# Feed-forward stages in two passes over the tokens, with the gate and up products taken by blocks, seven products for eight

## The chip, the cores and the metric

The kernel runs on one core of one Trainium2 chip. The metric is the device time of one execution in microseconds (us), given as the median of the runs. TensorE does the matrix products, VectorE (DVE), ScalarE (ACT) and GpSimd (POOL) the elementwise work, and the SyncE queue (SP) issues nearly all transfers.

## The reference, cut to what matters

One layer of an encoder over 1088 tokens (1024 of a prompt, 64 of a sample) of 1024 features, in float32. Two of its stages are the same feed-forward network with different weights, one ahead of the attention stage and one behind it:

```
def swiglu_ffn(x, g, w_in, w_out):
    h = rms_norm(x, g)
    gate, up = jnp.split(h @ w_in, 2, axis=-1)     # w_in: 1024 x 5632
    return (jax.nn.silu(gate) * up) @ w_out        # w_out: 2816 x 1024

x = x + 0.5 * swiglu_ffn(x, *ffn1)
... attention of two kinds, gates, projections ("mix" and "merge") ...
x = x + 0.5 * swiglu_ffn(x, *ffn2)
x = x + per_layer_embedding(x, pe, *ple)
```

## The kernel before

Everything lies transposed: features on the 128 partitions, tokens along the free dimension. `x`, and the normed operand `h`, are 8 tiles of 128 features by 1088 tokens. Each float32 product is made of three TensorE products in the one-pass format (fp32r): every operand is split into a rounded part `_hi` and a remainder `_lo`, and `three` (L518) adds up hi·hi, hi·lo and lo·hi in PSUM. Weights arrive as units of 128x1024 (512 KB) in a ring of three buffers; ACT rounds a unit (`split_hi`, L478) and DVE takes the remainder (`split_lo`, L483).

The tokens are cut into three chunks of 364, 364 and 360 (`CH`). The 2816 hidden features are 22 tiles, taken two at a time in 11 groups (`FF_GROUPS`). For a group, `group_hidden` makes two gate tiles and two up tiles: each is a unit, 3 chunks by 8 steps of the contraction by 3 products, 288 matmuls for the group. `group_output` multiplies the two hidden tiles by their 256 rows of `w_out` into all 8 tiles of `x`: 144 matmuls. So a group is 432 matmuls, a stage 4752, and the two stages 9504, of 363 columns in the mean.

PSUM has 8 banks; six turn in a ring (`BANKS`), each product chunk is an event `e` in one of them. `free_bank` lets TensorE start event e when DVE has freed event e-6. DVE multiplies gate and up by the norm's 1/rms (`read_scaled`, L1138), ACT takes the sigmoid (L892), DVE multiplies (L1160, L1168), ACT and DVE split the result (L858, L1144), and DVE adds the output chunks to `x` (`add_out`, L1177). The hidden tiles of a group have two buffers (`hid`), so that TensorE makes the hidden products of group g+1 before the output products of group g. The loop over groups has 5 iterations of two groups on each engine (`Fori`).

The norm enters late: h is x times the gain, and the sum of squares is needed only when the first PSUM chunk is read (`stats`, `roots`, `inverse` L1129). At the end of a stage, ACT and DVE make the next stage's `h_hi`, `h_lo` (`norm_hi`, `norm_lo` L1115) while the output is added up, and POOL adds the squares (`norm_sums`, L1471). POOL has no work in a stage's groups. The order on each engine is the program's; SP's queue loads each unit when its ring buffer is free (`load_unit`).

## Time and profile before

| what | value |
|---|---|
| median of 3 runs | 2633.47 us (2633.35 to 2634.78) |
| the profiled execution | 2638.77 us, its span 2637.1 us |
| TensorE busy | 2601.9 us, 99% of the span |
| DVE, ACT, POOL busy | 1335.8, 722.6 and 115.7 us |
| matmuls | 15684 |
| mean granted TensorE clock | 0.994 |

The profile is one execution, 5.3 us above the median. A busy time counts instructions that are pipelined into each other, so the starts of successive matmuls, not their durations, tell what one costs. Line numbers are those of the kernel above.

### The profile page before, as it was taken

To read this page: it belongs to the slowest core of one execution; us is meant where nothing else is said; L and a number is where in the kernel's file an instruction comes from. 1 tells how busy PE (TensorE), PEld (TensorE's weight loads), DVE (VectorE), ACT (ScalarE), POOL (GpSimd) and SP (SyncE) were. 2 spreads that over 40 slices of the span, in tenths; PEclk is the share of its full clock that TensorE was granted. 3 is DMA by queue.
4 is the path that set the end of the run, shared out by engine and by line. 5 is a ranking of instruction groups with operands and counts; after the bars stand their busy time and mean duration, and the time that the engine had idled before them with its cause. 6 is when DMAs were issued, how large, how long until landed. Compare 5 with 4: busy or idle time off the path is not lost.

```text
span 2637.1 us, 39357 instructions
## 1 busy us (share of the span) xinstructions
PE 2601.9 (99%) x15684; PEld 2450.6 (93%) x15684; DVE 1335.8 (51%) x2581; ACT 722.6 (27%) x1398; POOL 115.7 (4%) x156
## 2 busy tenths in 40 slices
PE   9999999999999899999999999999999999999999
PEld 9999999999998788777779989899999999999999
DVE  6444444444457675555433434554454444445664
ACT  5111111111124576555421111421111111111331
POOL 0000000000003000111100000300000000000210
PEclk9999999999999999999999999999999999999999
DMA  4111111111113211221131111111111111111112
GB/s 149 43 44 45 43 47 42 48 41 49 41 49 127 64 37 33 67 71 45 43 108 41 43 45 42 40 41 42 48 41 48 41 48 41 49 41 48 57 41 92
DMA packets 41677, 140.09 MB, mean 53 GB/s; under 512 B 5728, under 2 KB 8200, under 8 KB 41376
## 3 DMA queue, kind: packets, MB, share of 16 engines
q1 hardware_dynamic: 40944, 137.23, 16.5%
q8 instruction: 142, 2.33, 0.4%
q10 hardware_dynamic: 560, 0.28, 0.0%
q14 instruction: 31, 0.25, 0.0%
HBM read 122.91 MB, written 16.15 MB: 53 GB/s over the span
## 4 chain that ended last, share of the span: by engine, by line
PE 94%; DVE 3%; ACT 2%; issue 0%; ACTq 0%; DVEq 0%
PE psum L518 73%; PE psum L658 9%; PE psum L819 5%; PE psum L731 2%; PE psum L688 2%; PE psum L707 2%; PE psum L749 1%; ACT h_hi L864 1%; DVE w_lo L483 1%; ACT square L875 1%; DVE x L1177 0%; ACT w_hi L478 0%; DVE rstd L1129 0%; DVE ple_gate L1450 0%; ACT probs L976 0%
## 5 line engine op out<-in xcount | busy, mean ns | idle before, releaser
L518 PE MATMUL psum<-h_hi,w_hi 128*128 128x364 f32 (+1 forms) x2688 | 889.6, 331 | 14.6 <-DVE x L1177 10.7
L518 PE MATMUL psum<-h_hi,w_lo 128*128 128x364 f32 (+1 forms) x2688 | 885.7, 330 | 0.1
L518 PE MATMUL psum<-h_lo,w_hi 128*128 128x364 f32 (+1 forms) x2688 | 885.6, 329 | 0.0
L518 PEld LDWEIGHTS psum<-h_hi,w_hi 128*128 128x128 f32 x2688 | 507.4, 189 | 21.7 <-issue 10.2
L518 PEld LDWEIGHTS psum<-h_lo,w_hi 128*128 128x128 f32 x2688 | 507.1, 189 | 1.2
L518 PEld LDWEIGHTS psum<-h_hi,w_lo 128*128 128x128 f32 x2688 | 507.3, 189 | 0.0
L518 PE MATMUL psum<-hid_hi,w_hi 128*128 128x364 f32 x1296 | 425.9, 329 | 3.2 <-DVE hid_lo L1144 3.2
L518 PE MATMUL psum<-hid_lo,w_hi 128*128 128x364 f32 x1296 | 424.9, 328 | 0.0
L518 PE MATMUL psum<-hid_hi,w_lo 128*128 128x364 f32 x1296 | 424.5, 328 | 0.0
L1177 DVE SCALAR_TENSOR_TENSOR x<-psum,x 128x364 f32<-128x364 f32 (+1 forms) x624 | 318.8, 531 | 173.8 <-PE psum L518 173.4
L1138 DVE TENSOR_TENSOR pre<-psum,rstd 128x364 f32<-128x364 f32 x153 | 81.5, 535 | 393.0 <-PE psum L518 391.6
L478 ACT ACTIVATE w_hi<-w_raw 128x1024 fp32r<-128x1024 f32 x185 | 194.0, 1049 | 290.7 <-DMA w_raw<-w_units 290.7
L483 DVE TENSOR_TENSOR w_lo<-w_raw,w_hi 128x1024 fp32r<-128x1024 f32 x185 | 229.4, 1240 | 72.1 <-ACT w_hi L478 72.1
L518 PEld LDWEIGHTS psum<-hid_hi,w_hi 128*128 128x128 f32 x1296 | 243.2, 188 | 4.8 <-issue 4.3
L518 PEld LDWEIGHTS psum<-hid_lo,w_hi 128*128 128x128 f32 x1296 | 243.6, 188 | 0.4
L518 PEld LDWEIGHTS psum<-hid_hi,w_lo 128*128 128x128 f32 x1296 | 243.1, 188 | 0.0
L858 ACT ACTIVATE hid_hi<-prod 128x364 fp32r<-128x364 f32 x156 | 79.2, 507 | 534.3 <-DVE prod L1168 431.6
L892 ACT ACTIVATE sig<-pre 128x364 f32<-128x364 f32 x132 | 66.7, 507 | 553.2 <-DVE pre L1138 553.2
L1138 DVE TENSOR_TENSOR up<-psum,rstd 128x364 f32<-128x364 f32 x132 | 70.6, 535 | 248.9 <-PE psum L518 248.9
L658 PE MATMUL psum<-h_hi,w_hi 128*128 128x364 f32 (+1 forms) x456 | 159.7, 350 | 1.7 <-DVE q L1230 1.7
L658 PE MATMUL psum<-h_lo,w_hi 128*128 128x364 f32 (+1 forms) x456 | 157.9, 346 | 0.0
L658 PE MATMUL psum<-h_hi,w_lo 128*128 128x364 f32 (+1 forms) x456 | 156.8, 344 | 0.0
(137 smaller groups left out, 2127.4 us busy)
## 6 DMA issues: line engine op xcount, KB each, us to landing
w_raw<-w_units SPq DMA_DIRECT2D x193, 512.0 KB, 3.6
x<-x_t SPq DMA_DIRECT2D x8, 544.0 KB, 9.3
x_saved<-x SPq DMA_DIRECT2D x8, 544.0 KB, 5.4
x<-x_saved SPq DMA_DIRECT2D x8, 544.0 KB, 8.5
y_out<-x SPq DMA_DIRECT2D x8, 544.0 KB, 3.9
f_keys<-f_cumulative SPq DMA_DIRECT2D x4, 1024.0 KB, 6.4
f_samp<-f_cumulative SPq DMA_DIRECT2D x4, 576.0 KB, 7.1
kb_out<-k SPq DMA_DIRECT2D x4, 544.0 KB, 3.1
```

The source lines that it names most:

```text
L478: act.activation(w_hi[:, slot, :], w_raw[:, slot, :], ACT.Copy).then_inc(w_hi_done, 1)
L483: dve.tensor_tensor(w_lo[:, slot, :], w_raw[:, slot, :], w_hi[:, slot, :].bitcast(F32), ALU.subtract).then_inc(w_lo_done, 1)
L518: mm = pe.matmul(out, w[:, slot, w_cols], m, start=first and n == 0, stop=last and n == 2)
L658: mm = pe.matmul(psum[:, x % 2, 0:width], (w_hi, w_hi, w_lo)[way][:, slot, k * P:(k + 1) * P], (h_hi, h_lo, h_hi)[way][:, k, c0:c0 + width ...
L688: mm = pe.matmul(psum[0:rows, SC[h], at:at + width], q[hb:hb + HD, part["b"] * P:part["b"] * P + rows], keys, start=True, stop=True)
L707: mm = pe.transpose(out, cols, ident[0:rows, 0:rows])
L731: mm = pe.matmul(psum[hb:hb + HD, PV, col:col + rows], vals[0:width, hb:hb + HD], probs_t[0:width, h, j * P:j * P + rows], start=first, st ...
L819: mm = pe.matmul(psum[:, ev.mod(BANKS), 0:n], w_raw[:, slot, (4 * br + k) * P:(4 * br + k + 1) * P], o_t[:, 4 * br + k, c0:c0 + n], start= ...
L858: act.activation(hid[par][0][:, tile, c0:c0 + n], prod[:, (q + c).mod(2), 0:n], ACT.Copy).then_inc(hid_hi_done, 1)
L892: act.activation(sig[:, c0:c0 + n], pre[:, c0:c0 + n], ACT.Sigmoid).then_inc(sig_done, 1)
L1138: dve.tensor_tensor(out, psum[0:rows, e.mod(BANKS), 0:n], rstd[0:rows, c0:c0 + n], ALU.mult).then_inc(psum_free, 1)
L1177: dve.scalar_tensor_tensor(x[:, m, c0:c0 + n], psum[:, e.mod(BANKS), 0:n], half, x[:, m, c0:c0 + n], ALU.mult, ALU.add).then_inc(psum_free, 1)
```

## The change

Each feed-forward stage runs twice over its 11 groups, first for tokens 0 to 543 and then for 544 to 1087 (`HALF`), and loads its weights in both passes. A stage's gate part of a group (and likewise its up part) is a product of a 256x1024 weight block with 1024x544 operands. Both are cut in two along both dimensions: quarters of weights A11, A12, A22 and A21 (512 columns of a tile each), and quarters of operands B11, B12, B21, B22 of 4 tiles by 272 tokens (`HN`). Instead of eight products of quarters, seven products of sums of quarters are made (`PAIR_ORDER`); the four quarters of the result are sums of these.

- The operands are now normed first: DVE multiplies x by gain and 1/rms (`scaled_rows`), DVE and POOL make the differences T1 to T4, ACT and DVE split all seven (`operands_hi`, `operand_lo`). This stands ahead of the first product of each pass.
- The weight sums S1 to S4 are made by POOL for every pair of units (`combine`), and ACT and DVE split seven blocks of 512 in four steps (`block_hi`, `block_lo`).
- `pair` makes the seven products on TensorE: 4 steps by 3 products of 272 columns each, 84 matmuls. ACT copies the first product out of PSUM (`first_product`), DVE adds the others up (`quarters`, 7 instructions of 272 columns).
- POOL takes the remainder of the hidden tiles (`hidden2_lo`), which have one buffer.
- The output products have 272 columns: 96 matmuls for a group and pass (`group_out`); DVE adds them (`add_half`, 16 instructions).
- A group and pass is 264 matmuls; the stages together have 2 x 2 x 11 x 264 = 11616. The loop has 9 iterations of one group, in each of the four passes.
- The last output of the merge stage is cut into halves too (`merge_out_halves`: 192 matmuls of 272 columns for 144 of 363), and the first norm of the second feed-forward stage follows it at once.

```diff
+PAIR_ORDER = [(A11, B11), (S1, T1), (S3, T3), (S4, B22), (S2, T2), (A12, B21), (A22, T4)]
+BLOCK_STEPS = [(A11, 2), (S1, 2), (S2, 2), (S4, 1)]
...
# TensorE
+            def pair(q, e, slot, first=None):
+                for n, (block, operand) in enumerate(PAIR_ORDER):
+                    if n < 4:
+                        pe.wait_ge(pair_lo_done, (q.times(4) + n + 1).v)
+                    if first is not None:
+                        pe.wait_ge(h2_lo_done, 7 * first + operand + 1)
+                    free_bank(e + n)
+                    for k in range(KH):
+                        cols = slice(k * P, (k + 1) * P)
+                        mm = three(psum[:, (e + n).mod(BANKS), 0:HN],
+                                   (pair_hi[slot][:, block, cols], h2_hi[:, operand, k, :]),
+                                   (pair_lo[slot][:, block, cols], h2_lo[:, operand, k, :]), k == 0, k == KH - 1)
+                    mm.then_inc(psum_full, 1)
...
+            def ffn(stage):
+                def period(group, e):
+                    pair(group.times(2), e, 0)
+                    group_out(group - 1, e + 7)
+                    pair(group.times(2) + 1, e + 23, 1)
+
+                for t in range(2):
+                    number, e = stage["first"] + t, stage["e"] + E_PASS * t
+                    group = FF_GROUPS * number
+                    pair(At(2 * group), At(e), 0, number)
+                    pair(At(2 * group + 1), At(e + 7), 1)
+                    with pe.Fori(0, FF_GROUPS - 2) as i:
+                        period(At(group + 1, 1, i), At(e + 14, 30, i))
+                    if t == 0:
+                        half_stats(number + 1, sum_b, sum_b_done, KD * (number // 2 + 1))
+                    period(At(group + FF_GROUPS - 1), At(e + 14 + 30 * (FF_GROUPS - 2)))
+                    group_out(At(group + FF_GROUPS - 1), At(e + E_PASS - 16))
...
# VectorE
+            def operand_lo(number, operand):
+                dve.wait_ge(h2_hi_done, 7 * number + operand + 1)
+                dve.wait_ge(turned_t, 3 * number + {B11: 1, T1: 2, T3: 2, B22: 2}.get(operand, 3))
+                dve.wait_ge(t3_done, number + 1)
+                dve.tensor_tensor(h2_lo[:, operand, :, :], h2_raw[:, operand, :, :], h2_hi[:, operand, :, :].bitcast(F32),
+                                  ALU.subtract).then_inc(h2_lo_done, 1)
+            def first_operands(number):
+                third_difference(number)
+                block_lo(dve, q, 0, 0)
+                operand_lo(number, 0)
+                block_lo(dve, q, 0, 1)
+                for n in range(1, 4):
+                    operand_lo(number, n)
+                block_lo(dve, q, 0, 2)
+                operand_lo(number, 4)
+                operand_lo(number, 5)
+                block_lo(dve, q, 0, 3)
+                operand_lo(number, 6)
...
+                def period(t, group, e, more=True):
+                    out_lo(dve, group - 1, 0)
+                    out_lo(dve, group - 1, 1)
+                    gate_part(group, e)
+                    for n in range(16):
+                        add_half(t, e + 7, n, 0.5)
+                        if n in (6, 8, 10, 12):
+                            block_lo(dve, group.times(2) + 1, 1, n // 2 - 3)
+                    if more:
+                        for n in range(4):
+                            block_lo(dve, (group + 1).times(2), 0, n)
+                    other_part(group, e + 23)
...
+                    if t == 0 and stage is FFN1:
+                        half_inverse(number)
+                        for n in range(16):
+                            scaled_rows(number, n)
+                        first_operands(number)
+                    gate_part(group, e)
+                    if t == 0:
+                        for n in range(4):
+                            block_lo(dve, q + 1, 1, n)
+                    other_part(group, e + 7)
+                    for n in range(4):
+                        block_lo(dve, q + 2, 0, n)
...
+                    if t == 0:
+                        for n in range(4):
+                            scaled_rows(number + 1, n)
+                        for n in range(16):
+                            add_half(t, e_out, n, 0.5)
+                            if n < 12:
+                                scaled_rows(number + 1, 4 + n)
+                            if n == 12:
+                                third_difference(number + 1)
+                            if n == 13:
+                                operand_lo(number + 1, 0)
+                        for n in range(1, 7):
+                            operand_lo(number + 1, n)
+                        for n in range(4):
+                            block_lo(dve, (last + 1).times(2) + 1, 1, n)
...
# GpSimd
+            def combine(q, group, slot):
+                raw = pair_raw[slot]
+                pool.wait_ge(pair_in[slot], (group + 1).times(32).v)
+                pool.tensor_tensor(raw[:, S3, :], raw[:, A11, :], raw[:, S1, :], ALU.subtract).then_inc(combined, 1)
...
+            def differences(number):
+                pool.wait_ge(scaled, 16 * number + 8)
+                pool.tensor_tensor(h2_raw[:, T1, :, :], b12[:], h2_raw[:, B11, :, :], ALU.subtract).then_inc(turned_t, 1)
...
+                def period(group, more=True):
+                    combine(group.times(2) + 1, group, 1)
+                    if more:
+                        combine((group + 1).times(2), group + 1, 0)
+                    hidden2_lo(group)
```

## Rows read from the trace of the kernel before

**Rows 1.** The page, busy time (us, share of the span) and instructions of each engine
```profile
PE 2601.9 (99%) x15684; PEld 2450.6 (93%) x15684; DVE 1335.8 (51%) x2581; ACT 722.6 (27%) x1398; POOL 115.7 (4%) x156
```
**Rows 2.** Windows: stretch us, PE, PEld, DVE, ACT, POOL busy (instructions), clock, DMA, GB/s
```profile
36.00:792.00 756.00, 753.39 (x4528) 751.83 (x4527) 372.77 (x645) 135.77 (x209) 2.77 (x5) 1.00 0.15 45
792.00:842.00 50.00, 46.50 (x263) 44.93 (x261) 37.74 (x49) 24.61 (x47) 22.08 (x24) 0.97 0.43 142
1660.00:1724.00 64.00, 60.98 (x312) 54.00 (x310) 44.38 (x68) 31.25 (x61) 24.72 (x24) 0.97 0.10 34
```
**Rows 3.** The chain that ended last: start us, us, what
```profile
8.93 7.76 PE psum L518 x36
...
1360.65 14.64 PE psum L819 x48
...
2049.19 143.80 PE psum L518 x864
```
**Rows 4.** Timeline of TensorE, in one unit of the steady loop
```profile
504.41 0.33 PE L518 MATMUL psum<-h_hi,w_hi 128*128 128x360 f32 x1
...
508.41 0.33 PE L518 MATMUL psum<-h_hi,w_hi 128*128 128x364 f32 x1
...
512.40 0.33 PE L518 MATMUL psum<-h_hi,w_hi 128*128 128x364 f32 x1
```
**Rows 5.** Timeline of TensorE in the start, at the lower clock level
```profile
10.21 0.50 PE L518 MATMUL psum<-h_lo,w_hi 128*128 128x360 f32 x1
...
10.81 0.50 PE L518 MATMUL psum<-h_hi,w_hi 128*128 128x364 f32 x1
...
12.63 0.50 PE L518 MATMUL psum<-h_hi,w_hi 128*128 128x360 f32 x1
```
**Rows 6.** Windows, with the same columns: the stretch of rows 5
```profile
10.20:13.40 3.20, 3.20 (x12) 3.20 (x12) 2.43 (x2) 3.20 (x4) 0.00 (x0) 0.50 1.02 409
```
**Rows 7.** Timeline of TensorE in the attention stage: transposes
```profile
1035.84 1.03 PE L707 MATMUL psum<-consts,probs 128*128 128x128 f32 x8
```
**Rows 8.** Timeline of TensorE across an iteration's end
```profile
206.28 0.32 PE L518 MATMUL psum<-hid_hi,w_lo 128*128 128x360 f32 x1
207.17 0.42 PE L518 MATMUL psum<-h_hi,w_hi 128*128 128x364 f32 x1 [0.56 <-DVE x L1177]
...
209.92 0.33 PE L518 MATMUL psum<-h_lo,w_hi 128*128 128x364 f32 x1
210.32 0.32 PE L518 MATMUL psum<-h_hi,w_lo 128*128 128x364 f32 x1
```
**Rows 9.** Groups by line and form: busy us, mean ns, idle before
```profile
L483 DVE TENSOR_TENSOR w_lo<-w_raw,w_hi 128x1024 fp32r<-128x1024 f32 x185 | 229.4, 1240 | 72.1 <-ACT w_hi L478 72.1
L1177 DVE SCALAR_TENSOR_TENSOR x<-psum,x 128x364 f32<-128x364 f32 x416 | 215.3, 532 | 108.2 <-PE psum L518 107.8
L478 ACT ACTIVATE w_hi<-w_raw 128x1024 fp32r<-128x1024 f32 x185 | 194.0, 1049 | 290.7 <-DMA w_raw<-w_units 290.7
L1471 POOL TENSOR_TENSOR sumsq<-sumsq,square 128x364 f32<-128x364 f32 x42 | 46.8, 1134 | 15.2 <-ACT square L875 15.2
L1129 DVE RECIPROCAL rstd<-root 128x364 f32<-128x364 f32 x8 | 19.3, 2417 | 5.3 <-ACT root L880 5.3
```
**Rows 10.** Timeline of DVE: instructions that follow each other without a wait
```profile
43.06 1.42 DVE L1160 TENSOR_TENSOR pre<-pre,sig 128x364 f32<-128x364 f32 x3
```
**Rows 11.** Timeline of DVE and POOL at the end of the second feed-forward stage
```profile
2507.96 0.58 DVE L1115 SCALAR_TENSOR_TENSOR h_lo<-x,gain,h_hi 128x360 fp32r<-128x360 f32 x1
...
2508.70 6.78 POOL L1471 TENSOR_TENSOR sumsq<-sumsq,square 128x364 f32<-128x364 f32 x6 [2.64 <-ACT square L875]
...
2509.98 0.96 DVE L1177 SCALAR_TENSOR_TENSOR x<-psum,x 128x364 f32<-128x364 f32 x2
2510.87 6.02 DVE L1115 SCALAR_TENSOR_TENSOR h_lo<-x,gain,h_hi 128x364 fp32r<-128x364 f32 x6
```
**Rows 12.** Timeline of ACT at the start
```profile
5.21 1.06 ACT L478 ACTIVATE w_hi<-w_raw 128x1024 fp32r<-128x1024 f32 x1
```

More of the change, by code:

```diff
@@ L501, in head_parts, with norm_wait, three @@
             return [(i, part, h, 2 * i + h) for i, part in enumerate(it["parts"]) for h in range(2)]
-        def sumsq_count(norm):
-            return KD - 1 + 24 * (norm - 1)
-        def square_count(norm):
-            return KD + 24 * (norm - 1)
+        def norm_wait(m):
+            return NORM_TILE[m]
         @block.tensor
         def _(pe):
-            def three(out, w_cols, u, hi, lo, first, last, then=None):
-                slot = u.mod(W_RING)
-                for n, (w, m) in enumerate(((w_hi, hi), (w_hi, lo), (w_lo, hi))):
-                    mm = pe.matmul(out, w[:, slot, w_cols], m, start=first and n == 0, stop=last and n == 2)
+            def three(out, hi, lo, first, last, then=None):
+                for n, (w, m) in enumerate(((hi[0], hi[1]), (hi[0], lo[1]), (lo[0], hi[1]))):
+                    mm = pe.matmul(out, w, m, start=first and n == 0, stop=last and n == 2)
                     if then is not None and n == 0:
@@ L521, in three, with unit_three @@
                 return mm
+            def unit_three(out, w_cols, u, hi, lo, first, last, then=None):
+                slot = w_slot(u)
+                return three(out, (w_hi[:, slot, w_cols], hi), (w_lo[:, slot, w_cols], lo), first, last, then)
             def free_bank(e):
@@ L603, in stats, with half_stats @@
+            def half_stats(number, sums, sums_done, count):
+                pe.wait_ge(sums_done, count)
+                pe.wait_ge(half_root_done, 2 * number)
+                for i in range(2):
+                    pe.matmul(psum[:, 6 + i, 0:HN], ones[:], sums[:, HN * i:HN * (i + 1)], start=True,
+                              stop=True).then_inc(half_stat_full, 1)
             def stats(norm, chunks):
                 if chunks[0] == 0:
-                    pe.wait_ge(root_done, NCH * norm)
@@ new lines, in operands_hi @@
+            def operands_hi(number):
+                for operand in range(7):
+                    if operand in (B11, B21, B22):
+                        act.wait_ge(scaled, 16 * number + {B11: 4, B22: 12, B21: 16}[operand])
+                    elif operand == T3:
+                        act.wait_ge(t3_done, number + 1)
+                    else:
+                        act.wait_ge(turned_t, 3 * number + {T1: 1, T2: 2, T4: 3}[operand])
+                    act.activation(h2_hi[:, operand, :, :], h2_raw[:, operand, :, :], ACT.Copy).then_inc(h2_hi_done, 1)
@@ L1045, in _ @@
             act.wait_ge(set_up, 2)
-            act.activation(eps_root[:], eps[:], ACT.Sqrt)
+            half_roots(0)
+            act.wait_ge(gain_in, 16)
+            for n in range(4):
+                block_hi(act, At(0), At(0), 0, n)
+            operands_hi(0)
             act.wait_ge(table_out, 16)
-            ffn(FFN1, 0, 0, 0)
+            ffn(FFN1)
             u, s, e = At(MIX["u"]), At(MIX["s"]), At(MIX["e"])
             split_hi(act, u + 2, s + 2)
-            roots(1)
+            roots(0)
             mix()
@@ new lines, in hidden2_lo, with ffn @@
+            def hidden2_lo(group):
+                for n in range(4):
+                    pool.wait_ge(hid2_hi_done, (group.times(4) + n + 1).v)
+                    pool.tensor_tensor(quarter(hid2_lo, n), quarter(prod2, n), quarter(hid2_hi, n).bitcast(F32),
+                                       ALU.subtract).then_inc(hid2_lo_done, 1)
+            def ffn(stage):
+                def period(group, more=True):
+                    combine(group.times(2) + 1, group, 1)
+                    if more:
+                        combine((group + 1).times(2), group + 1, 0)
+                    hidden2_lo(group)
+                for t in range(2):
+                    number = stage["first"] + t
+                    group = At(FF_GROUPS * number)
+                    q = group.times(2)
+                    if t == 0:
+                        combine(q, group, 0)
+                    differences(number)
+                    combine(q + 1, group, 1)
+                    if t == 0:
+                        half_sums(number)
+                    combine(q + 2, group + 1, 0)
+                    hidden2_lo(group)
+                    with pool.Fori(0, FF_GROUPS - 2) as i:
+                        period(At(group.base + 1, 1, i))
+                    period(group + FF_GROUPS - 1, t == 0)
@@ L1475, in _ @@
+            ffn(FFN1)
+            norm_sums(0)
             for t in range(PAIRS):
```

772 lines of the change are left out of this document (512 added, 260 removed).

## Prediction

> **What bounds the kernel now.** Read the busy times first: TensorE is busy for 2601.9 of 2637.1 us, VectorE for half, POOL for 4% [rows 1]. The windows say that this holds inside the feed-forward groups, where nothing else comes near: in 756 us of the first stage TensorE is busy for 753.4 at the granted clock 1.00, VectorE for 372.8 [rows 2]. The chain then gives the price of a matmul: 864 of them, one loop iteration, take 143.80 us, so 166.4 ns each, weight load included [rows 3]. The 9504 matmuls of both stages cost 9504 x 166.4 ns = 1581.5 us, 60% of the span. What a matmul of 272 columns costs decides most of the case, and the trace has none in this format.
>
> **The price of 272 columns.** In the start the granted clock was 0.50, the lower level, 1.2 GHz [rows 6]. There two matmuls of 360 columns started 300 ns apart, and the six of 364 that followed took 1.82 us, 303 ns each [rows 5]: a column per cycle, nothing on top. At the upper level, 2.4 GHz, 363 columns would be 151.1 ns; the chain shows 166.4, an excess of 15.3. Nor does the excess behave simply: 24 matmuls of 360 columns took 4.00 us (166.7 ns each) and the next 24, of 364, 3.99 us (166.3) [rows 4]. Four columns should be 1.7 ns, and are not seen. So four readings are open for 272 columns:
> - column rate, the lower bound: 272/2.4 = 113.3 ns, and the 2.8 ns by which the two-pass product L819 (48 in 14.64 us, 305.0 ns each) exceeds two cycles for each of 363 columns [rows 3]: 116.1.
> - proportional to columns, as if operands arrived too slowly: 166.4 x 272/363 = 124.8.
> - a fixed excess: 113.3 + 15.3 = 128.7.
> - a floor for each pair of weight load and matmul, which rows 4 suggest: 166.4, the upper bound. Against it: eight transposes with 128x128 weights, each with its own load as every matmul here [rows 1], need 1.03 us in all [rows 7], under 130 ns for a pair, so loading weights alone doesn't set 166.
> I take the middle of the second and third, 126.7 ns: both explain an excess that appears only at the upper level. Then 11616 x 126.7 = 1471.7 us, a saving of 109.8; at 124.8 it is 131.8, at 128.7 it is 86.5.
>
> One rule speaks for more. The Trainium skill, page "TensorE: Matmul & The Clock Gate", section "Back-to-back issue gap", gives N/2.4 + 2.5 ns for an isolated warm matmul. L819, counted as two cycles a column, agrees (305.0 against 304.7); the fp32r rows don't (166.4 against 153.6 by the rule). By the rule 272 columns are 115.8 ns, the stages 1345 us, and the saving 236.
>
> **Does the loop keep TensorE fed?** A period is 264 matmuls, 33.4 us at 126.7 ns. VectorE's cost of a column follows from 1240 ns at 1024 columns and 532 at 364 [rows 9]: 1.07 ns. Three independent instructions of 364 columns took 1.42 us [rows 10], so starts lie 0.44 us apart; less 92 columns, 0.35 us at 272, and about 1.15 at 1024. A period has 14 instructions of `quarters`, 8 multiplications, 16 `add_half` (38 x 0.35 = 13.3), 6 block splits of 1024 and 2 of 512 (6 x 1.15 + 2 x 0.6 = 8.1) and 2 `out_lo` (2.3): 23.7 us. ACT, at about a nanosecond a column [rows 9], has some 14 us. POOL at 1134 ns for 364 columns [rows 9] needs about 1.6 us for each of 8 sums of 512 and 0.85 for each of 4 remainders of 272: 16.2.
>
> POOL and VectorE disturb each other. Beside POOL's additions, six `h_lo` took 6.02 us, 1.0 each, where one alone took 0.58; two `add_out` beside the same additions took 0.96, 0.48 each [rows 11]. So an instruction that reads two SBUF tensors pays about 0.42 us beside POOL, one that reads PSUM and SBUF nothing. The Trainium skill, page "SBUF — State Buffer", section "Who interferes with whom", states this as an exclusive lock between a two-SBUF-input VectorE instruction and a GpSimd instruction that reads SBUF; the trace agrees in which instructions pay. Of the period's 38 + 10 VectorE instructions 18 read two SBUF tensors: between 0 and 18 x 0.42 = 7.6 us more, 4 with POOL busy half the period. VectorE then has 23.7 to 31.3 of 33.4 us. Its order leaves room: the seventh product of a pair needs one PSUM sum, possible after the fifth; output event 7 of a period needs the first `add_half`. I count no stall. POOL's sums hide behind the 12 us of output products; if they didn't, every one of 44 periods would pay.
>
> **What the prologues cost.** Before, products started from unnormed x; now a serial chain of VectorE stands ahead of each pass.
> - Start of the first stage. Before, the first product started at 8.93 us [rows 3], and the trickle of x made it about 11 us in effect. Now, from ACT's first work at 5.2 us [rows 12]: eight squares of 544 columns at 0.6 (4.8), the sums, two roots and a table load (about 3), two reciprocals at 1.8 (2.4 at 364 columns [rows 9]; 3.7), 16 scalings of 272 at 0.42 (6.7): 23.4. Then T3 (1.2), a block split and the first operand's remainder (2.4): first product at 27. Behind it VectorE works off three more splits and six remainders (10.1), so the seventh product ends near 39. Twice, VectorE ends a pair with 4 multiplications and a block split that TensorE awaits: 3 us each. Two pairs are 21.3 us of TensorE; the third starts at 39 + 3 + 10.6 + 3 = 55.6, so 34 us are lost, 23 more than before. With POOL's T1, T2, T4 (1088 columns, 2.4 to 3.4 us each) and sums in the way, 11 more. Taken: 29 (23 to 34).
> - Start of the second stage: the same chain, partly under 12.1 us of output products: reciprocals and scalings interleaved with additions end at 19.5 us, operands and blocks at 33 to 44, where 22.8 would be TensorE's own; with the two waits, and less the 6 us that this junction loses now (3.0 idle of 64 us and a clock of 0.97 [rows 2]): taken 17 (12 to 23).
> - Change of pass, twice: the last output must await the hidden remainders and out weights uncovered (5 us); then 16 additions, 16 scalings, T3, 7 remainders and 4 block splits stand in one VectorE queue, and `quarters` behind them, so the seventh product can't start before 33 to 44 us, against 21 otherwise. With the wait ahead of the third pair: 20 each (15 to 25), 40.
> - Ends of stages, twice: the uncovered 5 us, and additions begin after three `norm_lo`; the unit for the next stage's first pair is split behind the last addition. 9 each (4 to 14), 18.
> - Iterations: the end of one costs 0.89 us between two starts and 0.40 at a later one [rows 8], 0.95 above two normal steps. There were 10, now 36: 26 x 0.95 = 25 (20 to 30).
> - Clock: each of these gaps may bring the lower level, as the window 792 to 842 us shows at 0.97 [rows 2]: 8 (0 to 15).
> Sum: 29 + 17 + 40 + 18 + 25 + 8 = 137 us; from 89 to 179 by its bounds. Transfers double for these weights but move at 45 GB/s in a stage where 409 were reached [rows 2, 6]: nothing. The merge's halves, 192 x 126.7 against 144 x 166.4 ns, are 24.3 against 24.0: nothing.
>
> **Sum.** -110 + 137 = +27 us on the profiled 2638.8; on the median, 5.3 lower, 2633.5 + 27 = 2661. Own range: 2633.5 - 131.8 + 89 = 2591 to 2633.5 - 86.5 + 179 = 2726.
>
> **Rivals.**
> - Column rate (chance 0.17, faster): 272 columns at 116.1 ns. 11616 x 116.1 = 1348.6, a saving of 233; against 137: 2633.5 - 96 = 2538, some 2515 to 2580 as VectorE (up to 31.3 us) nears the period of 30.7. For it: at the lower level columns alone set the pace [rows 5], L819 too [rows 3]. Against it: the 15.3 ns. It decides below 124 ns, where the saving exceeds 137. The rule of the Trainium skill cited above (page "TensorE: Matmul & The Clock Gate") would give this.
> - Floor (0.14, slower): 166.4 ns whatever the columns: 11616 x 166.4 = 1932.9, +351, and 137: about 3120. For it rows 4, against it rows 7 and the lower level.
> - VectorE and POOL bind the loop (0.07, slower): if each POOL sum blocks VectorE for its full 1.6 us, a period is about 36 us; 44 x 2.6 = 114 more: 2775.
> - The forecast (0.62).
>
> **Chances.** About 0.2% (5 us) is what can be told from no change. Within the forecast case a tenth lies within it and a sixth below it. Faster: 0.17 + 0.10 = 0.27; same 0.06; slower 0.67. The range for 8 in 10 reaches into the column rate and leaves out the floor and part of the third rival: 2515 to 2735.
>
> **What would show it.** In the profile after: the starts of successive matmuls of 272 columns, 127 ns apart (116 or 166 for the rivals); a period of 33.4 us without waits of TensorE inside; first product near 27 to 34 us; at the two pass changes 12 to 22 us of TensorE waiting for VectorE's remainders. It would be wrong if the spacing lies outside 124 to 130, or if POOL's sums stop VectorE inside the periods.

## Result and profile after

The changed kernel takes 2685.12 us (median; 2684.61 to 2688.51) against 2633.61 (2633.35 to 2634.78): 1.0197 times the time before, interval 1.018 to 1.0215, 51.5 us slower. The profiled execution is 2685.62 us, 46.9 above that of before. Forecast was 2661, slower, with an own range of 2591 to 2726. Times here and below are medians without three runs that took far longer, one each in experiments 7 and 9 and one of the kernel before beside experiment 11.

The page's busy times answer to [rows 1]: TensorE is busy for 75 us less, VectorE and POOL for 599 and 842 more.
```profile
PE 2526.8 (94%) x17870; PEld 2373.6 (88%) x17870; DVE 1934.4 (72%) x3441; ACT 1030.0 (38%) x1891; POOL 957.6 (36%) x704
```
A window over one period of the steady loop, and windows over the junctions, answer to [rows 2] (same columns). In the second fence are the first start up to the third pair (two rows), the change of pass up to its third pair (two), the second pass's loop, and the end of the stage; in the third the second stage's start and its change of pass.
```profile
116.00:149.30 33.30, 33.30 (x267) 33.30 (x266) 29.25 (x49) 12.64 (x20) 17.03 (x12) 1.00 0.29 95
```
```profile
0.00:32.68 32.68, 13.80 (x62) 11.30 (x63) 14.36 (x28) 14.90 (x20) 14.56 (x10) 0.79 0.81 289
32.68:82.56 49.88, 29.67 (x168) 28.29 (x169) 38.60 (x37) 20.24 (x31) 35.88 (x21) 0.77 0.13 43
...
426.64:449.74 23.10, 15.11 (x97) 14.71 (x97) 22.29 (x34) 4.57 (x5) 10.97 (x5) 0.80 0.15 46
449.74:480.98 31.24, 23.48 (x169) 22.69 (x169) 24.74 (x36) 12.34 (x20) 12.92 (x9) 0.94 0.20 66
480.98:816.18 335.20, 335.20 (x2640) 335.20 (x2640) 287.55 (x474) 122.60 (x194) 166.48 (x115) 0.99 0.26 88
816.18:840.61 24.43, 16.75 (x108) 16.26 (x106) 21.60 (x37) 21.09 (x43) 20.69 (x19) 0.86 0.42 148
```
```profile
1710.19:1750.87 40.68, 25.48 (x197) 24.91 (x197) 32.35 (x55) 17.32 (x29) 25.01 (x23) 0.86 0.20 68
1750.87:1796.63 45.76, 28.38 (x168) 27.40 (x169) 31.93 (x37) 18.20 (x29) 35.62 (x21) 0.80 0.13 46
...
2142.20:2164.39 22.19, 14.16 (x96) 13.76 (x97) 22.19 (x34) 4.58 (x5) 10.98 (x5) 0.81 0.16 48
2164.39:2196.90 32.51, 25.50 (x168) 25.09 (x169) 24.54 (x36) 12.34 (x20) 12.94 (x9) 0.87 0.18 63
```
Inside the loop TensorE never waits: a period of 264 matmuls is 33.3 us, VectorE is busy for 29.2 of it. The chain answers to [rows 3]; its loops give the price, 335.50 us for 2640 matmuls, 127.1 ns each, of which the first 24 started 227 ns apart; without these 126.15 (from start to start, the last 2615 lie 126.0 apart).
```profile
23.26 7.90 POOL h_raw L1821
...
82.56 301.82 PE psum L630 x2376
...
480.98 335.50 PE psum L630 x2640
```
TensorE's waits by releaser (total us, times, longest) say where the loss lies: remainders of operands (`h_lo`), blocks (`gate_lo`, `other_lo`) and output weights (`w_lo`), and sums (`steps`), all of VectorE, and none of it in a period of the loops:
```profile
PE psum L630 <- DVE h_lo L1413: 50.1, 5, 17.8
PE psum L630 <- DVE gate_lo L586: 34.8, 7, 7.1
PE psum L630 <- DVE w_lo L595: 23.3, 4, 5.8
PE psum L630 <- DVE steps L1438: 10.7, 4, 3.2
PE psum L630 <- DVE other_lo L586: 6.7, 2, 3.3
```
So the saving is 1581.5 - 11616 x 0.12615 = 116 us, and the losses, with the 46.9 between the two profiled executions, 163. By junction, each stretch less its products at 126.15 ns:
- First start: the third pair starts at 82.56, two pairs are 21.2, so 61.4 are lost, 50 more than the 11 of before.
- Second stage's start: from the merge's halves at 1710.19 to the third pair at 1796.63 are 86.4, less 24.2 and 21.2: 41, 35 more than before.
- Changes of pass: from the end of the last pair (426.64 less a wait of 6.1) to the third pair of the new pass 60.4, less 96 and 168 matmuls: 27.1; the second one 27.5.
- Ends of stages: 24.4 us where 13.7 are products, 10.7 against a wait of 2.3 before; twice 8.3 more.
- What is left over is some 7 us: two waits behind reciprocals (2.3 and 2.5), slow first matmuls of each loop, less 8 that before lost in its loops and in the attention stage.

How VectorE and POOL hold each other up shows in the timelines. At the change of pass a scaling that meets POOL's T1 (2.53 us, from 433.38) takes 2.63; the next, alone, 0.48; the additions between, with one operand in PSUM, 0.43.
```profile
433.38 2.53 POOL L1821 TENSOR_TENSOR h_raw<-b,h_raw 128x1088 f32<-128x1088 f32 x1 [6.84 <-DVE b L1401]
...
433.57 2.63 DVE L1401 SCALAR_TENSOR_TENSOR h_raw<-x,gain,rstd 128x272 f32<-128x272 f32 x1
436.13 0.43 DVE L1469 SCALAR_TENSOR_TENSOR x<-psum,x 128x272 f32<-128x272 f32 x1
436.48 0.48 DVE L1401 SCALAR_TENSOR_TENSOR h_raw<-x,gain,rstd 128x272 f32<-128x272 f32 x1
```
At the second stage's start it is POOL that waits: T4, 2.5 us of work, takes 11.70 while VectorE's subtractions follow each other without a break, and then VectorE waits 2.46 us. The row names no releaser for that wait, but the remainder behind it, T2's, overwrites what T4 reads (`h2_lo` lies on the memory of `h2_raw`), so the program lets it start only after T4, which ends at 1759.01.
```profile
1747.31 11.70 POOL L1828 TENSOR_TENSOR h_raw<-h_raw 128x1088 f32<-128x1088 f32 x1 [1.96 <-DVE h_raw L1401]
```
VectorE's remainders of the same stretch:
```profile
1751.83 3.68 DVE L1413 TENSOR_TENSOR h_lo<-h_raw,h_hi 128x1088 fp32r<-128x1088 f32 x3
...
1759.10 4.56 DVE L1413 TENSOR_TENSOR h_lo<-h_raw,h_hi 128x1088 fp32r<-128x1088 f32 x2 [2.46 <-issue]
```

### The profile page after: what moved, and what is told of

Same layout as the page of the kernel before. It is cut to its first block, busy times and chain, and to the rows that moved or that the text cites. A ratio compares the mean times of both kernels' runs of the same rounds, so it can differ in the third digit from the quotient of the medians.

```text
span 2683.8 us, 48405 instructions
## 1 busy us (share of the span) xinstructions
PE 2526.8 (94%) x17870; PEld 2373.6 (88%) x17870; DVE 1934.4 (72%) x3441; ACT 1030.0 (38%) x1891; POOL 957.6 (36%) x704
## 3 DMA queue, kind: packets, MB, share of 16 engines
q1 hardware_dynamic: 61104, 206.44, 22.8%
q8 instruction: 75, 1.23, 0.2%
## 4 chain that ended last, share of the span: by engine, by line
PE 87%; DVE 7%; issue 2%; POOL 2%; ACT 1%; POOLq 0%; DVEq 0%; ACTq 0%
PE psum L630 65%; PE psum L819 9%; PE psum L981 4%; PE psum L849 2%; PE psum L892 2%; PE psum L868 2%; PE psum L910 1%; DVE h_lo L1413 1%; DVE h_raw L1401 1%; POOL sumsq L1804 1%; DVE prod L1462 1%; DVE rstd L1391 1%; DVE gate_lo L586 1%; DVE x L1469 0%; DVE other_lo L586 0%
## 5 line engine op out<-in xcount | busy, mean ns | idle before, releaser
L630 PE MATMUL psum<-hid_hi,w_hi 128*128 128x272 f32 (+2 forms) x1664 | 493.4, 297 | 30.9 <-DVE w_lo L595 23.3
L630 PE MATMUL psum<-hid_lo,w_hi 128*128 128x272 f32 (+2 forms) x1664 | 492.5, 296 | 0.0
L630 PE MATMUL psum<-hid_hi,w_lo 128*128 128x272 f32 (+2 forms) x1664 | 491.7, 295 | 0.0
L630 PE MATMUL psum<-h_hi,gate_hi 128*128 128x272 f32 x1232 | 370.2, 300 | 96.2 <-DVE h_lo L1413 50.1
L630 PE MATMUL psum<-h_hi,gate_lo 128*128 128x272 f32 x1232 | 367.0, 298 | 0.0
L630 PE MATMUL psum<-h_lo,gate_hi 128*128 128x272 f32 x1232 | 365.4, 297 | 0.0
L630 PE MATMUL psum<-h_hi,other_hi 128*128 128x272 f32 x1232 | 358.9, 291 | 6.7 <-DVE other_lo L586 6.7
L630 PE MATMUL psum<-h_hi,other_lo 128*128 128x272 f32 x1232 | 357.7, 290 | 0.0
L630 PE MATMUL psum<-h_lo,other_hi 128*128 128x272 f32 x1232 | 356.3, 289 | 0.0
L1469 DVE SCALAR_TENSOR_TENSOR x<-psum,x 128x272 f32<-128x272 f32 x736 | 287.9, 429 | 37.5 <-PE psum L630 36.8
```

Of the source, the lines that this page charges most:

```text
L630: mm = pe.matmul(out, w, m, start=first and n == 0, stop=last and n == 2)
L1469: dve.scalar_tensor_tensor(x[:, m, c0:c0 + HN], bank(e + n), half, x[:, m, c0:c0 + HN], ALU.mult, ALU.add).then_inc(psum_free, 1)
```

## Experiments

Each edits the changed kernel; times stand against its 2685.1 us, ratios against the kernel before, which ran beside each (2633.6 to 2635.3). The diffs are shortened, some of their lines put in words.

**1. T1, T2 and T4 on VectorE.**
```diff
 # VectorE, scaled_rows(number, n)
+                if n in (7, 11, 15):
+                    difference(number, n)      # T1, T2, T4
 # POOL
-                    differences(number)
```


> T1, T2 and T4 are computed on VectorE, behind the 8th, 12th and 16th scaling, in place of POOL; POOL's sums of blocks stay where they are. Theory (VectorE and POOL take turns, each instruction with two SBUF inputs waiting for the other engine's whole instruction, and POOL starving while VectorE's follow each other): POOL's 7.89 us T1 of the first start and 11.70 us T4 of the second stage's start become VectorE instructions of 1.28 us. VectorE gets 3 x 1.28 = 3.8 us more in each of four prologues, and POOL's sums of the second block now fall among the scalings. Net 3 to 6 us less at the first start, about 8 less at the second stage's, 0 to 3 less at each change of pass: about 2670 us (2662 to 2680). Rival (the disturbance is the 0.42 us an instruction that the prediction took, and VectorE's own work sets the prologues): four times 3.8 us more, about 2700.

Measured: 2667.0 us (ratio 1.0121, 1.0104 to 1.0138), 18 less. Each difference takes 1.29 us on VectorE. The first start gains 8.3 us though POOL's sums of the second block now cost the first scalings 3.1 (four took 4.74, 1.64 after).
```profile
19.79 4.74 DVE L1401 SCALAR_TENSOR_TENSOR h_raw<-x,gain,rstd 128x272 f32<-128x272 f32 x4
...
26.21 1.29 DVE L1411 TENSOR_TENSOR h_raw<-b,h_raw 128x1088 f32<-128x1088 f32 x1
```
VectorE has 15 us more to do and the kernel is 18 us faster. What the turns with POOL cost shows in the same four block splits and seven remainders of the first start: 26.6 us in the changed kernel (27.60 to 54.24, with 2.4 of waiting for T1), 12.5 here (34.57 to 47.07), where POOL gets next to nothing done beside them. So at that start the turns weigh more than VectorE's own work.

**2. POOL idle while operands are prepared** (with edit 1).
```diff
                     combine(q, group, 0)
+                    pool.wait_ge(h2_lo_done, 7 * (number + 1))
                     combine(q + 1, group, 1)
```


> As the run with T1, T2 and T4 on VectorE, and POOL's sums of the second block (with what stands behind them on POOL) wait until VectorE has written the last operand remainder, so that POOL is idle while VectorE prepares operands. Theory of the turns: h_lo falls from 2.0 to 2.7 us to about 1.3 in every prologue; VectorE's chain from the reciprocals to the last operand at the first start falls from 38 us to about 28, at the second stage's by about as much, at the changes of pass by about 5 each: some 30 us less than after, about 2655 (2645 to 2665). Rival (VectorE's work is what counts, POOL's share is small): the sums come later and delay the second pair by up to 5 us in each of four prologues, 2690 to 2720.

Measured: 2678.2 us (1.0162, 1.0145 to 1.0179), 11 more than edit 1. VectorE's chain at the first start is the 28 us that the theory gave (16.68 to 44.35), every remainder 1.23 to 1.28 (first row), where in the changed kernel three beside POOL's sums took 8.13 (second row):
```profile
35.32 3.69 DVE L1423 TENSOR_TENSOR h_lo<-h_raw,h_hi 128x1088 fp32r<-128x1088 f32 x3
```
```profile
35.91 8.13 DVE L1413 TENSOR_TENSOR h_lo<-h_raw,h_hi 128x1088 fp32r<-128x1088 f32 x3
```
But TensorE then waits for the second block, whose sums start only there (13.7 us in two waits where after had 6.7):
```profile
PE psum L630 <- DVE other_lo L586: 13.7, 2, 6.8
```
The mechanism held; the total lies between the two ranges, above the theory's 2645 to 2665 and below the rival's 2690 to 2720. In this order POOL's sums cost either VectorE, which they hold up, or TensorE, which waits for them.

**3. The last group's remainders on VectorE.**
```diff
 # ACT and VectorE, last period of a pass, ahead of the hidden sums
+                    if final: out_hi / out_lo of both output units
 # VectorE, behind other_part
+                    if final: hid2_lo = prod2 - hid2_hi, four quarters
 # POOL
-                    hidden2_lo(group)
+                    if not final: hidden2_lo(group)
```


> In the last group of each pass the hidden remainders are subtracted on VectorE in place of POOL, and the output weights are split before the hidden sums. Theory: TensorE's 6.1 us ahead of the last output products, at four places, is the chain product, sums, ACT's hi, POOL's four remainders of 0.9 to 1.1 us, then the weights; with VectorE's 0.36 a remainder about 2.4 us less each: about 2675 (2671 to 2679). Rival (the wait is given back at once, because VectorE's queue behind the output sets when the next products start): within 3 us of 2685.

Measured: 2680.0 us (1.0167, 1.015 to 1.0184), 5 less. The waits ahead of the last output products fall from 6.1 to 3.75 us, 2.4 each as expected, at all four places, but half is given back: behind the new pass's operands TensorE waits as long as before (h_lo 50.1 us in both).

**4. Three groups an iteration.**
```diff
-                    with pe.Fori(0, FF_GROUPS - 2) as i:
-                        period(At(group + 1, 1, i), At(e + 14, 30, i))
+                    with pe.Fori(0, 3) as i:
+                        for k in range(3):
+                            period(At(group + 1 + k, 3, i), At(e + 14 + 30 * k, 90, i))
 # likewise on ACT, VectorE, POOL and SP
```


> The loops over groups run 3 iterations of three groups in place of 9 of one, on all engines: 792 matmuls an iteration, near the 864 of the kernel before, and 24 iteration ends fewer. The prediction's term (0.95 us an end): 23 us less, 2662. What the trace after shows (no start of a matmul later than 0.19 us between 88 and 190 us, so an end costs nothing): no change, 2682 to 2688. A third reading (an end costs when the body is too long, whatever ends it): gaps of 0.9 us reappear at 12 ends, about 2696.

Measured: 2695.1 us (1.0223, 1.0206 to 1.024), 10 more. With fewer iteration ends the kernel is slower, so it is not the number of ends that costs. In both loops of the first stage there is no gap; in the second stage the first matmul behind an end starts 1.63 and 1.97 us after the one before it in the first pass, 1.80 and 1.57 in the second, some 6.5 of the 10 us in all. The queue that loads instructions carries 24 and 23 packets in these two loops, in those of the first stage, without gaps, 6 and 8; in the changed kernel it carries 2 where the fence below has 24.
```profile
1900.61 0.29 PE L630 MATMUL psum<-h_hi,other_lo 128*128 128x272 f32 x1
1902.24 0.39 PE L630 MATMUL psum<-h_hi,gate_hi 128*128 128x272 f32 x1 [1.34 <-DVE prod L1451]
```
```profile
q8 instruction: 24, 0.39, 0.5%
```
In the kernel before, the same queue carries 43 packets in 60 to 780 us of its loop of 864 matmuls:
```profile
q8 instruction: 43, 0.70, 0.4%
```
So the third reading, for the second stage alone: the total fits it (2696), the place doesn't. That the loads cause the gaps is argued from their coming together, not shown.

**5. What a width costs.**
```diff
+            for n in (364, 364, 512, 448, 400, 364, 360, 336, 320, 304, 288, 272, 256, 240, 224, 192, 160, 128):
+                for b in range(8):
+                    for k in range(4):
+                        three(psum[:, b, 0:n], (w_hi[.., k], h_hi[:, k, 0:n]), (w_lo[.., k], h_lo[:, k, 0:n]), ...)
```


> Behind the whole of the work TensorE runs 18 bursts of 96 matmuls in the same three-product form (weights 128x128, fp32r), of 364, 364, 512, 448, 400, 364, 360, 336, 320, 304, 288, 272, 256, 240, 224, 192, 160 and 128 columns; their results are thrown away, and the time is longer by the bursts alone. Readings of the 166.4 ns at 364 columns: proportional to columns gives 234 ns at 512, 124.8 at 272 and 58.7 at 128; a fixed excess of 15.3 ns gives 228.6, 128.7 and 68.6; a floor for weight load and matmul gives one value over a range of widths and then a fall to the next. The 126.15 ns seen at 272 lies between the first two, so a step between widths is possible: then 360 and 364 cost the same, and somewhere between 272 and 360 the price jumps by more than the columns explain.

Measured in the one profiled execution, by windows that each hold one burst of 96 (instructions of the neighbours are counted in): 364, 512, 400, 360, then 304, 272, 256, 240, 224 and 128 columns.
```profile
2700.42:2716.42 16.00, 16.00 (x97) 1.00 0.00 1
2716.42:2738.19 21.77, 21.77 (x97) 1.00 0.00 1
2757.64:2774.96 17.32, 17.32 (x98) 1.00 0.00 0
2790.95:2806.74 15.79, 15.79 (x97) 1.00 0.00 1
...
2835.55:2848.78 13.23, 13.23 (x98) 1.00 0.01 1
2861.42:2873.46 12.04, 12.04 (x99) 1.00 0.00 1
2873.46:2884.96 11.50, 11.50 (x98) 1.00 0.00 0
2884.96:2895.72 10.76, 10.76 (x99) 1.00 0.01 2
2895.72:2906.43 10.71, 10.71 (x99) 1.00 0.01 2
2927.84:2938.60 10.76, 10.76 (x98) 1.00 0.01 2
```
Divided by 96: 166.7 ns at 364, 226.8 at 512, 180.4 at 400, 164.5 at 360, 137.8 at 304, 125.4 at 272, 119.8 at 256, and 112 at 240, 224 and 128. Two of the readings are both there: N/2.4 and 11 to 15 ns (N the columns), and from 240 columns down a floor of 112 ns. No step lies between 272 and 360.

**6. The second pass takes the first pass's operands.**
```diff
-                            scaled_rows(number + 1, 4 + n)       # and the four ahead of it
-                                third_difference(number + 1)
-                            operand_lo(number + 1, n)
 # ACT: operands_hi(number + 1) left out; POOL: differences(number) only for t == 0
```


> The second pass of each stage takes the operands of the first pass: its scalings, differences and splits (h_raw, T1 to T4, h_hi, h_lo) are left out, so its outputs are those of other tokens; roots, weights, sums and products all stay. Theory (VectorE's preparation is what TensorE waits for): the first pair starts right behind the last output products, about 10 us earlier, and runs without stalls; the wait ahead of the third pair stays, since weights have to land and be summed. About 15 us less at each change of pass: about 2655 (2648 to 2662). Rival (the change of pass costs because the pipeline runs empty, whatever VectorE prepares): 5 us less each, about 2675.

Measured: 2656.2 us (1.0076, 1.006 to 1.0093), 29 less, as the theory gave. The last output products now run without a wait (13.62 us) and the first pair behind them at once:
```profile
430.33:443.95 13.62, 13.62 (x97) 13.62 (x98) 7.60 (x16) 3.06 (x4) 5.99 (x4) 0.88 0.14 40
443.95:469.09 25.14, 21.35 (x171) 21.14 (x169) 14.68 (x29) 6.21 (x13) 7.44 (x6) 0.97 0.30 99
```
So about half of what the two changes of pass cost is the preparation of operands; the other half is left when nothing is prepared, and by the waits in this run it is the pipeline running empty: remainders of the last group, landing and sums of the third block.

**7. First reordering** (with edits 1 and 3).
```diff
 # VectorE, first group of a pass
+                    if t == 0: block_lo(q + 1) x4      # ahead of the gate sums
                     gate_part(group, e)
+                    block_lo(dve, q + 2, 0, 0)         # ahead of the up sums
                     other_part(group, e + 7)
 # POOL: combine(q + 2) ahead of the last four squares' sums
```


> Differences on VectorE and the last group's remainders on VectorE as in the two runs of these; besides, at the first group of a pass the second block is split ahead of the gate sums (3.6 us of TensorE's wait at each of two stage starts), POOL sums the third block ahead of the last four squares, and the third block's first split stands ahead of the up product's sums (some 7 us at each stage start, 3 at each change of pass). Theory (all of the loss is order in VectorE's and POOL's queues): 18 + 5 + 7 + 14 + 6 = 50 us less than after, about 2635 (2625 to 2655), level with the kernel before. Rival (each wait taken away uncovers the weights' landing, some 8 us behind the first pair, and POOL's 5.2 us of sums): no more than 10 us below the two runs together, 2650 to 2662.

Measured: 2660.3 us (1.0095, 1.0079 to 1.0111), the rival's range. VectorE stands before the third block's split, waiting 6.75 us for POOL (whose sums start at 58.55, when the weights land), while TensorE fills PSUM and waits inside the up product, up to 4.5 us:
```profile
63.95 2.33 DVE L586 TENSOR_TENSOR gate_lo<-gate_raw,gate_hi 128x1024 fp32r<-128x1024 f32 x1 [6.75 <-POOL gate_raw L1835]
```

**8. More sums in the loop.**
```diff
+                for n in range(2):
+                    S3 = A11 - S1, once more           # 512 columns in periods, 8 in prologues
                 S3 = A11 - S1
```


> In every period POOL's first sum of each block is done three times in place of once (the same result), four more POOL instructions of 512 columns a period, 5 to 9 us on top of the 17.1 that POOL is busy; VectorE is busy for 29.2 of 33.3 us there and has 4.1 left. The prediction's third rival (VectorE and POOL bind the loop, each POOL sum stopping VectorE for its length) would be near: the period grows by 1 to 4 us, 40 periods, 2725 to 2845. If the loop has the room that the forecast gave it (VectorE waits only when POOL came first, and its queue makes it up while it waits for TensorE): no more than 10 us, 2683 to 2695.

Measured: 2720.6 us (1.0325, 1.0308 to 1.0341), 35 more, between the two: 0.85 us in each of 40 periods, whose length is now 34.15 (from 133.22 to 167.37 in the chain). VectorE's four gate products, 1.49 us alone, take 4.37 beside POOL, its additions come late (though seven of them run in 2.51 us beside POOL, without a stop), and TensorE waits for PSUM.
```profile
128.44 4.37 DVE L1456 TENSOR_TENSOR gate<-gate,prod 128x272 f32<-128x272 f32 x4
132.73 2.51 DVE L1470 SCALAR_TENSOR_TENSOR x<-psum,x 128x272 f32<-128x272 f32 x7
```
```profile
PE psum L631 <- DVE x L1470: 24.9, 37, 1.1
```
POOL does stop VectorE inside periods: its 17.0 us of a period are now 22.8 (133.22 to 167.37). The free time isn't used up, for VectorE is busy for 31.1 of 34.15 us. What counts is where the stop falls: the gate products stand ahead of the additions that free PSUM. In the changed kernel they took 2.16 us there (129.27 to 131.43) and TensorE didn't wait.

**9. TensorE's waits filled.**
```diff
+            def filler(e, n):
+                free_bank(e)
+                for _ in range(n):
+                    pe.matmul(psum[:, e.mod(BANKS), 0:384], ones[:], consts[:], start=True, stop=True)
```


> The changed kernel with TensorE's waits filled: ahead of the first three pairs of each pass, and of the last output products, TensorE does 8 to 36 matmuls of 384 columns in fp32 (0.32 us each at the upper level) whose results are overwritten; each filling is shorter than the wait that it stands in. In the trace after, 342 matmuls of 272 columns behind such waits start 227 ns apart in place of 126, which is 34 us. Theory (TensorE's lower clock follows its idling, so that the prediction's 8 us for the clock was too small): with the waits filled most of them run at 126 ns, 20 to 30 us less, 2655 to 2665. Rival (the clock falls whatever TensorE does there, or the filling delays as much as it gives): 2680 to 2695.

Measured: 2715.7 us (1.0309, 1.029 to 1.0328), 31 more. The fillings took 0.64 us each, not 0.32 (each leaves two matmuls of 0.32 in the trace), so most outlast the waits. What it does show: behind a filled wait the loop starts at the upper level, where after had 0.50 (first row: this run, second: after, both the start of the loop).
```profile
86.63:97.00 10.37, 10.37 (x83) 10.24 (x82) 7.50 (x9) 2.77 (x5) 6.34 (x4) 1.00 0.01 2
```
```profile
82.56:86.00 3.44, 3.44 (x15) 3.44 (x16) 3.44 (x3) 2.31 (x5) 3.44 (x3) 0.50 0.00 0
```
As a price of the clock it is inconclusive; run 11 repeats it with sizes that fit.

**10. Second order** (with edits 1 and 3).
```diff
 # VectorE, up product of a pass's first group: splits behind the sums, not ahead
                 quarters(group.times(2) + 1, e, prod2)
+                if first: block_lo((group + 1).times(2)) x4
 # TensorE, change of pass
-                    pair(At(2 * group), At(e), 0, number)
+                    pair(At(2 * group), At(e - 8 * t), 0, number)
+                    if t: group_out(At(group - 1), At(e - 9), (1,))   # second half of the last group
 # its eight additions, loads and waits follow on the other engines
```


> Differences on VectorE and the last group's remainders on VectorE as before; at a stage's start the second block is split ahead of the gate sums, the third block's splits stand right behind the up product's sums, and POOL sums the third block ahead of the last four squares; at the change of pass the second half of the last group's output products moves behind the first pair of the new pass, with its eight additions, so that the third block's weights land under it. Theory (order in the queues, and weights that land in time): 5 us less each for the second and third pair at two stage starts, 7 less at each change of pass, 9 for the remainders, from the 2667 of the differences alone: about 2632 (2625 to 2642), level with the kernel before. Rival (the weights' landing and POOL's sums take over, as in the first reordering): 2650 to 2660.

Measured: 2645.5 us (1.0047, 1.0034 to 1.0061), 40 less. It leaves the products as they are and changes the order of the work and which engine does some of it: that is more than three quarters of the 51.5. The third pair of the first pass starts at 66.5 us (82.6 after), from the merge's halves to that of the second stage are 71.4 us (86.4), and from the end of the last pair to the third of the new pass 54.5 (60.4). TensorE's waits at these products fall from 139 us in all to 107: those for operands and blocks have shrunk, while six waits, 36.4 us, have no releaser in the profile: two of 11.4 ahead of the new passes' first pairs and four of some 3.4 ahead of the last output products.
```profile
PE psum L630 <- DVE h_lo L1426: 36.9, 2, 22.5
PE psum L630 <- issue: 36.4, 6, 11.4
PE psum L630 <- DVE gate_lo L586: 12.2, 7, 3.2
```

**11. Second order, reciprocals moved, waits filled to size.**
```diff
 # VectorE, last period of the first pass
-                        half_inverse(number + 1)                # ahead of the period
+                    half_inverse(inverse, (0,))                 # behind out_lo
+                        if n == 1: half_inverse(inverse, (1,))  # behind the second addition
 # TensorE: fillings of run 9 with 33, 20, 16 ahead of first pairs, 0 to 5 elsewhere
```


> The second order (2645.5 us), with two things more. First, the two reciprocals of the second pass move: one behind the output weights' remainders of the last period, one behind its second addition, since ahead of that period they hold the sums up and TensorE waits 2.3 and 3.0 us. Second, the waits that are left are filled as before, sized by what the fillings took there (0.64 us each, twice the 0.32 reckoned): 33, 20 and 16 ahead of the first pairs, 2 to 4 ahead of the third, 5 ahead of the last output products. Theory: about 8 us less for the reciprocals with the slow matmuls behind them, 5 to 10 less for the lower clock: about 2630 (2625 to 2638), at or just below the kernel before (2633.6). Rival (VectorE sets the time of each first pair whatever the clock, and the reciprocals only move the wait): 2640 to 2648.

Measured: 2641.6 us (1.0024, 1.0015 to 1.0033), 4 less than run 10 (5 to 6 less when each is set against the kernel before that ran beside it), the rival's side. By the starts of the matmuls, those some 227 ns apart are an excess of 25 us in run 10 and of 10 here. But the first pair of the first pass lies between 37.2 and 53.4 us in both, at a granted clock of 0.83 in run 10 (first row) and 1.00 here (second row): TensorE arrives earlier at the same remainders and waits there.
```profile
37.20:53.40 16.20, 14.11 (x86) 13.39 (x87) 16.13 (x19) 10.47 (x15) 8.38 (x3) 0.83 0.00 2
```
```profile
37.20:53.40 16.20, 11.86 (x85) 11.01 (x86) 16.13 (x19) 10.36 (x15) 9.00 (x3) 1.00 0.00 1
```
There the clock was a mark of the waits, not a cost beside them. Elsewhere the run prices it less well: fillings also delay (the third pair starts at 66.5 us in run 10, at 67.9 here), and of the two waits behind the reciprocals, moved in the same run, one is 1 us shorter. It is the fastest version of the change, and still 6 to 7 us slower than the kernel before.

## Why the prediction was right, and where it was off

- **The price of 272 columns** was right: 126.15 ns against 126.7, the saving 116 us against 110. The mean of two readings was luck in part: run 5 shows the fixed excess, with 12 ns at 272, not 15.3, and a floor, at 112 ns. The remark on four columns that cost nothing is true of the kernel before (over its first loop the gate and up products start 166.6 ns apart at 360 columns, 166.5 at 364), but it doesn't carry over: in the bursts of run 5 the two differ by 2.2 ns. What holds 360 columns at 166.6 there stays open. The rule of the Trainium skill, page "TensorE: Matmul & The Clock Gate", section "Back-to-back issue gap", gives 115.8 ns, an estimate for 272 columns, and misses by 10. The Trainium skill, page "TensorE: Matmul & The Clock Gate", section "LDWEIGHTS (loading the stationary operand)", gives a load P/1.2 ns for its P columns, so 106.7 for 128, an estimate near the 112 of the floor; the prediction hadn't weighed it. That the load sets the floor is not shown by a run.
- **No stall in the loop** was right: 33.3 us a period (33.4 forecast), VectorE 29.2 (23.7 to 31.3), POOL 17.0 (16.2). Its margin was thinner than "0.07" sounds: run 8, with 6 us more of POOL in a period, has stalls.
- **The price of a turn** is the step that was off most. "An instruction that reads two SBUF tensors pays about 0.42 us beside POOL" was a mean over 364-column instructions [rows 11], spread over a whole prologue. The rows after show that it waits for all of POOL's instruction (2.63 us behind a T1 of 2.53), and that POOL can starve (11.70 for 2.5). The Trainium skill, page "SBUF — State Buffer", section "SBUF: two separate sides", says of the shared ports that whichever of the two engines starts first has them for its whole instruction while the other blocks, and the rows agree (2.63 against 2.53 us). The prediction cited the lock and priced it by the mean: 11 us at most for all that POOL does at the first start, where the splits and remainders alone lost 14 (26.6 against 12.5, run 1).
- **The prologues**, taken at 29, 17 and 40, were 50, 35 and 54 us. The first start was reckoned with the third pair at 55.6, or 66.6 with POOL in the way; it came at 82.6. Missing beside the turns: the third block's landing and POOL's sums (7 us at each stage start, over 4 at each change of pass), and POOL's squares ahead of these sums. The first product, at 32.7, was inside 27 to 34; the waits at a change of pass, 16 us for VectorE (11 of them for remainders of operands and blocks, the others for sums and additions) and 6 ahead of the outputs, lie within the 12 to 22 forecast, at its upper end if all are counted.
- **Ends of stages**: 9 each forecast, 8.3 measured.
- **Iterations**: 25 us forecast, nothing measured. The row of before put over half of its 0.89 us down to a wait for VectorE's addition [rows 8]; it was priced as if each iteration's end brought it. Run 4, with a long body, has such gaps in one stage, the changed kernel, with a short one, has none; why is open.
- **Clock**: 8 us forecast as a term of its own; some 340 matmuls that start 227 ns apart are 34 us, but many of them run while TensorE is waiting for VectorE between products anyway: run 11 takes 15 us of such excess away and gains 4, with the fillings' own delays in it.
- In sum 163 us of losses against 137, and a saving of 116 against 110: 47 in the profiled execution against 27. That the forecast came this near was luck in part: the prologues cost 53 us more than reckoned, and half of it was covered by the iteration ends that cost nothing.
- The bounds of the losses add up to 93 and 180, not 89 and 179, so the range should have been 2595 to 2727; the time lies within both.

What stays open: why bodies of 792 matmuls show gaps in one stage and not in the other; why a waiting POOL instruction is let in between VectorE's in some stretches (first start, from 35.9 us) and not in others (1747.3 to 1756.6); and how much of the first start is forced, since no run gave POOL's sums to another engine, or the remainders memory of their own, without which they wait for POOL's differences.

## What to carry to other kernels

Price Strassen's scheme by its two parts: seven products for eight save 12 x 88 x 0.126 = 133 us here, while blocks of 272 columns in place of 363 cost 12672 x 0.12615 - 1581.5 = 17, and would cost far more below 240 columns, where a matmul gets no cheaper (run 5). Its sums need operands that are finished before the first product, so every start and every change of pass exposes a serial chain, here 27 to 61 us at four places, and that chain has to be priced before the products. Before work goes to POOL, look whether VectorE's instructions beside it read two SBUF tensors: each then waits out POOL's instruction or keeps POOL waiting, and a difference that takes 1.3 us on VectorE can take 8 to 12 on POOL.

## What was unexpected

- A matmul of this format costs the same from 128 to 240 columns, 112 ns, and above that 0.42 ns a column and 11 to 15 ns.
- POOL's T4 waited some 9 us while eight VectorE instructions ran (1747.2 to 1756.6 us), although it was ready just behind the start of the first: the turns aren't shared evenly.
- Longer loop bodies were slower (10 us with 792 matmuls for 264), with gaps in the two loops that had more instruction loads.
- Filled waits raise the mean granted clock from 0.977 in run 10 to 0.994 in run 11 and yet give back only a few us.
